# A tenth fast gate chunk, later turned tiles, and a new order around the convolution

## The diff under test

Chunk 10 of both feed-forward nets gets three seven-product pairs. Its inner product stays in `parts`, so chunk 9's tiles in `hT_hi` and `hT_lo`, which lie under it, are written in the down product's second quad, and the four `close` steps and `hidden` of chunk 10 stand in the down product's first two quads. Ahead of the convolution the statistics are computed in another order, the second token tile is scaled on VectorE and then transposed (before, it was multiplied by a diagonal matrix), and unit 0 of the first weights is split by VectorE. Behind the convolution GpSimd waits for the diagonal before it splits the last unit of the quad. Only the lines that move semaphore counts alone are left out.

```diff
--- before.py
+++ after.py
@@ -49,14 +49,14 @@
 RING = 4
 LAST = CCH - 1
 PE_WARM = 6
-TURN_WARM = 14
+TURN_WARM = 16
 PAIRED = 5
 SINGLE = TAPS - 2 * PAIRED
 LAST_PE = 17
 LAST_DVE = TAPS - LAST_PE
 
 TILE_ORDER = (0, 2, 3, 1)
-FAST_CHUNKS = range(1, FFC - 1)
+FAST_CHUNKS = range(1, FFC)
 RESCALED = ((4, 4), (0, 2), (2, 2))
 
 
...
...
...
@@ -489,6 +492,9 @@
 
             return hT[:, bass.ts(i, 4), t * P:(t + 1) * P].rearrange("p k (i b) -> p k i b", b=32)
 
+        def normed_rows(c):
+            return conv[:, 2 * c:2 * c + 2, :].rearrange("p k n -> p (k n)")
+
         def chain_bank(n):
 
             return 7 if n == LAST - 1 else 4 + n % 2
@@ -558,6 +564,8 @@
             def fetch_hidden(i, layer):
 
                 sp.wait_ge(hid_stored, i * 16 + (FFC * layer + 1) * 16)
+                if i == FFC - 1:
+                    sp.wait_ge(hT_lo_ready, 22 * layer + 20)
                 src = d_hid.rearrange("t (i a) (q n) -> q a (t i) n", a=32, n=P)
                 for quadrant in range(4):
                     dst = tok[32 * quadrant:32 * (quadrant + 1), 0:DA].rearrange("p (i n) -> p i n", n=P)
@@ -639,9 +647,11 @@
                 y = [(y_var_ready, 2 * e + t + 1, y_rs[:, t:t + 1], y_var[:, t, 1:2], y_rs_ready) for t in range(T)]
                 x_ = [(x_var_ready, 2 * e + t + 3, x_rs[:, t:t + 1], x_var[:, t, 1:2], x_rs_ready) for t in range(T)]
                 if e == 1:
-                    for root in (y[0], x_[0], y[1], x_[1]):
+                    for root in (y[0], y[1], x_[0], x_[1]):
                         inv_root(*root)
-                    for s in range(4):
+                    pool.wait_ge(rows_normed, 4)
+                    pool.wait_ge(lo_ready_pool, lo_pool_count(Q_PW1, 0))
+                    for s in range(1, 4):
                         split(Q_PW1, s)
                 else:
                     for root in y if e == 3 else y + x_:
@@ -706,6 +716,7 @@
             load_post(2)
             nc.gpsimd.memset(bias_rows[:].bitcast(F32), 0.0).then_inc(bias_cleared, 1)
             inv_root(cvar_ready, 1, crs[:], cvar[:, :, 1], crs_ready)
+            pool.wait_ge(crs_diag_ready, 1)
             split(Q_PW2, 3)
             norm_out(2)
             split_aside(Q_F1)
@@ -978,7 +989,9 @@
                         else:
                             for s in range(4):
                                 split(q, s)
-                                if j == 0 and c == 0 and s == 0:
+                                if j == 0 and c == 1 and s == 1:
+                                    for t in range(T):
+                                        act.wait_ge(hid_turned[t], FFC * layer + FFC)
                                     hi_hid(FFC - 2, 0)
                                     hi_hid(FFC - 2, 1)
                         if j == 0 and c == 0:
@@ -1012,16 +1025,14 @@
 
             square_y(1, 1, 0, (2, 3))
             split(Q_PW1, 0)
-            square_x(2, 0, range(4))
+            square_x(2, 0, (0, 1))
             square_y(1, 1, 1, (2, 3))
+            square_x(2, 0, (2, 3))
+            square_x(2, 1, (0,))
+            spread_rs(2, 0)
+            square_x(2, 1, (1, 2, 3))
+            hi_xc(0, range(8))
             split(Q_PW1, 1)
-            spread_rs(2, 0)
-            for c in range(4):
-                square_x(2, 1, (c,))
-                if c:
-                    hi_xc(0, (2 * c - 2, 2 * c - 1))
-            hi_xc(0, (6, 7))
-            spread_rs(2, 1)
             hi_xc(1, range(8))
             hi_xc(0, range(8, 12))
             split(Q_PW1, 2)
@@ -1419,13 +1430,13 @@
                 def hidden(i, t):
                     dve.wait_ge(silu_ready, i * 2 + (22 * layer + t + 1))
                     up = parts[:, 2 * t + 1, :] if i in FAST_CHUNKS else acc[:, private_bank(par, t, 1), :]
-                    nc.vector.scalar_tensor_tensor(inner(t), up, x_rs[:, t:t + 1],
+                    nc.vector.scalar_tensor_tensor(up if i == FFC - 1 else inner(t), up, x_rs[:, t:t + 1],
                                                    turned_inner(t), ALU.mult, ALU.mult).then_inc(hid_ready, 1)
 
                 def turn_hidden(i, t):
                     dve.wait_ge(hid_ready, i * 2 + (22 * layer + t + 1))
                     nc.vector.transpose(turned_inner(t),
-                                        inner(t)).then_inc(hid_turned[t], 1)
+                                        parts[:, 2 * t + 1, :] if i == FFC - 1 else inner(t)).then_inc(hid_turned[t], 1)
 
                 def lo_hid(i, t):
                     dve.wait_ge(hT_hi_ready, i * 2 + (22 * layer + t + 1))
@@ -1593,24 +1604,40 @@
                             a0, a1 = SUM_BATCHES[c]
                             k = 4 * (FAST_DOWN[1][0] + a0)
                             split(q, 0)
-                            if c:
+                            if c == 0:
+                                split(q, 1)
+                                split(q, 2)
+                            else:
                                 lo_batch(c - 1)
                             if c == 1:
-                                turn_hidden(FFC - 1, 0)
-                                turn_hidden(FFC - 1, 1)
+                                for t in range(T):
+                                    hidden(FFC - 1, t)
+                                for t in range(T):
+                                    turn_hidden(FFC - 1, t)
                             if c == 0:
+                                for h in range(2):
+                                    for t in range(T):
+                                        wait_sum(dve, t, gu0_ready, FFC + 11 * layer, qd - 1)
+                                        close(closing(layer, FFC - 2), par, parts, t, h)
+                                    if h == 0:
+                                        split(q, 3)
+                            dve.wait_ge(hT_lo_ready, 22 * layer + (18 if c < 2 else 20))
+                            dve.wait_ge(rows_lo_ready, rows + c + 1)
+                            join_rows(down_raw_sum[:], first_tiles(hT_hi, k, a1 - a0), first_tiles(hT_lo, k, a1 - a0), a1 - a0)
+                            if c:
+                                split(q, 1)
+                            sum_rows(down_raw_sum[:], a1 - a0, rows + c + 2)
+                            if c:
+                                split(q, 2)
+                            if c == 1:
+                                dve.wait_ge(sums_used, gate_sum(layer, FFC - 1, 3))
                                 lo_hid(FFC - 2, 0)
                                 lo_hid(FFC - 2, 1)
-                                dve.wait_ge(hT_lo_ready, 22 * layer + 20)
-                            dve.wait_ge(rows_lo_ready, rows + c + 1)
-                            join_rows(down_raw_sum[:], first_tiles(hT_hi, k, a1 - a0), first_tiles(hT_lo, k, a1 - a0), a1 - a0)
-                            split(q, 1)
-                            sum_rows(down_raw_sum[:], a1 - a0, rows + c + 2)
-                            split(q, 2)
                             if c == 3:
                                 lo_hid(FFC - 1, 0)
                                 lo_hid(FFC - 1, 1)
-                            split(q, 3)
+                            if c:
+                                split(q, 3)
                         elif c == FFC - 1:
                             split(q, 0)
                             split(q, 1)
@@ -1627,9 +1654,6 @@
                             split(q, 3)
                         else:
                             split_quad(q)
-                        if j == 0 and c == 0:
-                            hidden(FFC - 1, 0)
-                            hidden(FFC - 1, 1)
                         if j == 0 and c == len(SUM_BATCHES) - 1:
                             lo_batch(c)
                         if j == 1 and c == 0:
@@ -1663,12 +1687,21 @@
             mean_square(y_sums, y_var, 0, y_square(1, 0, 3) + 1, y_var_ready)
             gain_y(1, 1, 0, (3,))
             add_y(1, 1, 0, range(4))
-            mean_square(x_sums, x_var, 0, x_square(2, 0, 3) + 1, x_var_ready)
             gain_y(1, 1, 1, (2,))
             mean_square(y_sums, y_var, 1, y_square(1, 1, 3) + 1, y_var_ready)
             gain_y(1, 1, 1, (3,))
-            add_y(1, 1, 1, range(4))
+            add_y(1, 1, 1, (0,))
+            mean_square(x_sums, x_var, 0, x_square(2, 0, 3) + 1, x_var_ready)
+            add_y(1, 1, 1, (1, 2, 3))
+            dve.wait_ge(hi_ready, hi_count(Q_PW1, 0))
+            nc.vector.tensor_tensor(w_lo[:, 0, :], raw[:, 0, :], w_hi[:, 0, :], ALU.subtract).then_inc(lo_ready_pool, 1)
             mean_square(x_sums, x_var, 1, x_square(2, 1, 3) + 1, x_var_ready)
+            dve.wait_ge(units_used, used_count(Q_PW1 - 1, 3))
+            for c in range(4):
+                dve.wait_ge(x_rs_ready, 6)
+                dve.wait_ge(x_ready, added(2, 1, c))
+                nc.vector.tensor_scalar(normed_rows(c), x[:, 1, c * BANK:(c + 1) * BANK], x_rs[:, 1:2], None,
```

(18 more changed lines are left out.)

## The program it belongs to

```python
def conformer_conv_layer(x, ...):
    h = rms_norm(x, norm_pre)
    p = h @ w_pw1 + b_pw1
    g = p[..., :D_C] * sigmoid(p[..., D_C:])
    conv = causal_depthwise_conv(g, w_dw, width=31) + b_dw
    c = silu(layer_norm(conv, ln_g, ln_b))
    y = c @ w_pw2 + b_pw2
    return x + rms_norm(y, norm_post)

def swiglu_ffn(x, norm_pre, w_gate, w_up, w_down, norm_post):
    h = rms_norm(x, norm_pre)
    a = silu(h @ w_gate) * (h @ w_up)
    return x + rms_norm(a @ w_down, norm_post)
```

## Baseline

| | |
|---|---|
| median of 3 runs | 1957.16 us (1954.14 to 1958.0) |
| profiled execution, its own time and span | 1953.62 us, 1951.9 us |
| granted TensorE clock, mean | 0.999 |
| PE busy | 1935.0 us (99%) |
| DVE busy | 1630.3 us (84%) |
| ACT busy | 1114.5 us (57%) |
| POOL busy | 245.1 us (13%) |
| chain that ended last | PE 96%, DVE 1%, ACT 1%, issue 1% |
| `w_hi` of one unit on ACT, mean of 632 | 1.055 us |
| `w_lo` of one unit on DVE, mean of 546 | 1.219 us |

### Profiler output for the unedited kernel

One profiled execution on the slowest core, in us unless ns is written; L12 is line 12 of the kernel. 1 busy time (PEld: TensorE's weight loads), 2 busy tenths in 40 slices (PEclk: granted clock), 3 DMA queues, 4 the chain that ended last, 5 costly groups with the idle time before them and its releaser, 6 DMA issues.

```text
span 1951.9 us, 26355 instructions
## 1 busy us (share of the span) xinstructions
PE 1935.0 (99%) x9588; PEld 1643.2 (84%) x9588; DVE 1630.3 (84%) x2099; ACT 1114.5 (57%) x1429; POOL 245.1 (13%) x145
## 2 busy tenths in 40 slices
PE   9999999999999999999999999999999999999998
PEld 7898888888888888888899988788888888888886
DVE  5755479999999878788699996689999999698787
ACT  6544465555655545555778876465555555455454
POOL 1000000000000000000589950000000000000000
PEclk9999999999999999999999999999999999999999
DMA  9646557677777776666355545457777777866564
GB/s 337 232 142 193 183 181 218 209 230 230 235 233 232 248 224 208 208 193 213 136 192 176 186 139 194 162 192 223 235 235 226 216 226 231 269 202 215 192 213 155
DMA packets 136250, 408.11 MB, mean 209 GB/s; under 512 B 13570, under 2 KB 36738, under 8 KB 135618
## 3 DMA queue, kind: packets, MB, share of 16 engines
q1 hardware_dynamic: 134036, 396.83, 64.3%
q0 software_dynamic: 2096, 9.70, 1.3%
HBM read 392.84 MB, written 13.63 MB: 208 GB/s over the span
## 4 chain that ended last, share of the span: by engine, by line
PE 96%; DVE 1%; ACT 1%; issue 1%; DMA 0%; POOL 0%; SPq 0%; DVEq 0%; ACTq 0%; POOLq 0%
PE acc L1853 63%; PE acc L2047 7%; PE acc L2045 7%; PE acc L2046 7%; PE acc L1864 4%; PE acc L1866 4%; PE acc L1865 4%; PE acc L2215 0%; DMA raw<-in_units 0%; PE acc L1907 0%; DVE w_lo L1176 0%; ACT w_hi L735 0%; DVE x L1212 0%; PE acc L1905 0%; DVE conv L1798 0%
## 5 line engine op out<-in xcount | busy, mean ns | idle before, releaser
L735 ACT ACTIVATE w_hi<-raw 128x1024 fp32r<-128x1024 f32 x632 | 654.7, 1055 | 667.4 <-DVE raw L1454 307.9
L1176 DVE TENSOR_TENSOR w_lo<-raw,w_hi 128x1024 fp32r<-128x1024 f32 x546 | 651.9, 1219 | 176.3 <-ACT w_hi L735 174.8
L1853 PE MATMUL acc<-w_hi,xT_hi 128*128 128x512 f32 x1112 | 344.1, 391 | 2.0 <-DVE w_lo L1178 1.4
L1853 PE MATMUL acc<-w_lo,xT_hi 128*128 128x512 f32 x1112 | 342.7, 389 | 0.0
L1853 PE MATMUL acc<-w_hi,xT_lo 128*128 128x512 f32 x1112 | 342.4, 389 | 0.0
L1853 PEld LDWEIGHTS acc<-w_hi,xT_hi 128*128 128x128 f32 x1112 | 207.6, 188 | 47.5 <-issue 3.2
L1853 PEld LDWEIGHTS acc<-w_lo,xT_hi 128*128 128x128 f32 x1112 | 208.7, 188 | 43.6
L1853 PEld LDWEIGHTS acc<-w_hi,xT_lo 128*128 128x128 f32 x1112 | 208.7, 188 | 43.6
L1864 PE MATMUL acc<-xT_hi,w_hi 128*128 128x256 f32 x640 | 181.3, 283 | 0.0
L1866 PE MATMUL acc<-xT_hi,w_lo 128*128 128x256 f32 x640 | 181.1, 283 | 0.0
L1865 PE MATMUL acc<-xT_lo,w_hi 128*128 128x256 f32 x640 | 181.1, 283 | 0.0
(11 more groups left out here) (281 smaller groups left out, 3111.1 us busy)
## 6 DMA issues: line engine op xcount, KB each, us to landing
raw<-in_units SPq DMA_DIRECT2D x702, 512.0 KB, 4.3
hid_turned_blocks<-tok SPq DMA_DIRECT2D x22, 512.0 KB, 5.3
tok<-hid_turned_blocks SPq DMA_DIRECT2D x88, 128.0 KB, 5.3
gpost<-in_post POOLq DMA_DIRECT2D x4, 1024.0 KB, 6.8
x<-in_x POOLq DMA_DIRECT2D x4, 512.0 KB, 8.2
c_raw<-in_consts POOLq DMA_DIRECT2D x4, 512.0 KB, 7.2
out<-x SPq DMA_DIRECT2D x8, 256.0 KB, 2.8
xT_raw<-in_xT SPq DMA_DIRECT2D x3, 512.0 KB, 8.2
```

The lines of the kernel that those rows point to most:

```text
L735: nc.scalar.activation(w_hi[:, s, :], raw[:, s, :], ACT.Copy, scale=scale).then_inc(hi_ready, 1)
L1176: ins = nc.vector.tensor_tensor(w_lo[:, s, :], raw[:, s, :], w_hi[:, s, :], ALU.subtract)
L1853: last = mm(acc[:, 4 * par + 2 * t + h, :], xs, ws[:, s, h * BANK:(h + 1) * BANK], start=start and ws is w_hi and xs is xh, stop=stop and ...
```

## Measured

New time over old: 1.003, so close to no change.

The changed kernel takes 1961.08 us (median of 18 runs, 1958.31 to 1965.19) against 1955.41 us before (18 runs): ratio 1.003, 95% interval 1.0023 to 1.0036. It is slower. The two profiled executions lie 9.6 us apart (spans 1951.9 and 1961.5 us), more than the medians do; they are read here for where the time goes, the medians for how much.

A forecast was written before the change was run, and what follows sets the result against it. TensorE was taken to bound the kernel nearly everywhere; -4.1 (products), -2.0 (diagonal), -0.8 (ahead of the convolution) and +5.0 (opening waits) summed to -1.9 us, giving 1955.2 us, range 1951.0 to 1958.5.

The forecast's parts named there:

- the step: Down product's opening: VectorE's chain of some 15.9 us makes TensorE wait 2.3 to 2.7 us per layer, about 5.0 us.
- Chunk 10's products: Chunk 10, both layers: three seven-product pairs each drop 18 matmuls of 0.227 us, a gain of 4.1 us.
- The diagonal: Behind the convolution: with GpSimd's split held back, TensorE gets the diagonal about 2.0 us earlier.
- Ahead of the convolution: Second token tile: scaled rows come earlier and turn faster, but VectorE's low parts set the start; gain 0.8 us.
- the strongest way to the other side: Opening waits grow to 5 us per layer, convolution's order gains nothing: about 1961 us; chance of slower 0.07.

## Afterwards

### Why the prediction was wrong

**Main cause.** The change makes TensorE wait at the opening of each down product, because it lengthens the chain that leads to the second quad's weights: unit 2 of the first quad, four closes and a split, join and sums of the first rows, ScalarE's copy of those rows, and only then the next units. All of it stands behind raw weights that now arrive late. In the traces the two openings cost 7.2 us in layer 0 and 8.0 us in layer 1, more than all gains. Moving only the first row sums ahead of unit 2 and the closes, with the same work and with the weights nearly as late (1.5 us into the product, against 2.4), brought the kernel from 1.003 to 0.9979 of the time before (1950.42 us): about 10 us hung on that order.

**Where the step failed.** The prediction added up this chain, from the closes to the low part of the second quad's second unit, as 15.9 us, let it start together with the product, and so put the wait at 2.3 to 2.7 us per layer, about 5.0 us in all. The chain's length was right: 15.8 us from the first close to that low part in the changed kernel (715.12 to 730.96). Its start was wrong. The sum had no term for the arrival of the raw weights, and the closes began 4.6 us after the product (715.12 against 710.50) in layer 0 and 4.2 us after it (1719.90 against 1715.71) in layer 1. In layer 0 VectorE sat idle 4.39 us for unit 2's high part, and ScalarE in turn waited 5.14 us for the raw weights. So the first unit of the second quad, which by the prediction's own terms would have been ready 9.9 us into the product, ahead of its turn at 10.9, was waited for 3.66 us, and the second started 6.9 us late (6.5 in layer 1). The weights were late because VectorE split the last gate quad's unit 2 only behind the seven-product pair's sums, so that the next load into its slot went out 7.1 us ahead of the product in place of 11, and because it then took 9.4 us.

**What was left out: the gain load.** Making chunk 10 a fast chunk keeps `gpost` in use through its sums, so GpSimd's 1 MB load moved from 672.47 to 702.93 us, next to the late weight loads. With the load put off by nine quads, the changed kernel took 1958.1 us (1.0011): some 3 us of the loss. With the row sums moved ahead of the closes it mattered little: 1950.42 us with the load at the opening, 1948.96 with it put off, a difference within the intervals. In the kernel before, the load at the opening cost nothing (1956.45 us, 1.0002), but there the weights had been asked for some 5 us ahead of it.

**What was left out: the clock.** After two of the four waits in the openings TensorE ran at half clock for a few microseconds. In layer 0 the granted clock was 0.50 from 726 to 728 us, after TensorE had stood still from 721.5 to 725.2; the twelve matmuls of that unit took 1.6 us more than 2.73. The Trainium skill (TensorE: Matmul & The Clock Gate, Part 1) says that the array's clock is throttled by default and that activity releases it; the trace agrees, 0.50 after the wait and 1.00 again some 3 us later. In layer 0 the half clock cost nothing in the end: the next unit's low part was ready only at 730.96, and TensorE still waited 1.34 us for it. In layer 1 half clock followed the second wait, no wait came behind it, and the unit took 1.5 us longer: 6.5 us of late start and these 1.5 make up the 8.0. With the row sums first, the waits of 1.62 and 1.43 us left in the openings had a clock of 1.00 behind them.

**What was right.** Chunk 10's products: 18 fewer matmuls of 0.227 us, and layer 0's down product began 1.74 us earlier, where 2.05 was reckoned; in layer 1 only 0.37 us came, in part because TensorE waited 1.1 us in an earlier gate chunk, a wait that the kernel before does not have and whose cause stays open. The diagonal: the stretch with the convolution became 2.07 us shorter, 2.0 forecast; it took 0.48 us in place of 2.56 once GpSimd held its split back. The Trainium skill (GPSIMD Engine Reference, the row on SBUF interfaces in its table of figures) says that GpSimd shares them with VectorE and contends with VectorE instructions in a 2-port mode or with two SBUF inputs; the trace agrees that the two get in each other's way, 2.56 us beside the split and 0.48 without it, and does not show which of these cases it was. Ahead of the convolution 1.42 us came where 0.8 was granted, and VectorE's low parts set the start there, as forecast (a wait of 1.3 us). Put in alone, the part around the convolution took 1953.66 us (0.9982).

**Which way it ended.** The prediction named waits of 5 us per layer as the strongest way to the other side, with about 1961 us. That the total fits is luck: its sum was 3.9 us over a median of 1957.16 us, the measured one is 5.7 us over 1955.41; it let the convolution's order gain nothing, and the openings cost more.

### What to carry to other kernels

When work is moved to a place where another engine was several microseconds ahead, that slack is not a constant: look at when the buffers it lives on come free and which loads start then, for every buffer that the change holds longer. A chain that is summed up needs its start as a term of its own. In an in-order queue, put work whose inputs are ready ahead of work that waits for a transfer, above all when a second engine waits for its outcome. And a TensorE wait costs more than its length if the clock falls behind it and the next unit is there already, as in layer 1 here (1.5 us); where the next unit is late as well, as in layer 0, the slow stretch is hidden.

### What the runs showed of the hardware

The granted clock did not follow the length of one wait alone: in layer 1 of the changed kernel a wait of 3.23 us was followed by matmuls at the full pitch, and a second one of 2.86 us, 3 us after it, by half clock (0.50 from 1736 to 1738 us):

```profile
1729.98 0.70 PE L1886 MATMUL acc<-w_hi,hT_hi 128*128 128x512 f32 x2 [3.23 <-DVE w_lo L1187]
1730.51 0.61 PE L1886 MATMUL acc<-w_lo,hT_hi 128*128 128x512 f32 x2
...
1735.80 1.22 PE L1886 MATMUL acc<-w_hi,hT_hi 128*128 128x512 f32 x2 [2.86 <-DVE w_lo L1187]
1736.82 1.06 PE L1886 MATMUL acc<-w_lo,hT_hi 128*128 128x512 f32 x2
```

Nor did half clock need a long wait. In three of the five profiled executions with the new order around the convolution the clock also fell late in the convolution, after sixteen matmuls of one column each, with no wait above 0.36 us there: with the row sums first it was 0.50 from 1142 to 1144 us, and the next 34 matmuls took 9.27 us, against 7.58 in the kernel before, where it stayed at 1.00:

```profile
1141.62 7.58 PE L2215 MATMUL acc<-last_prod,ident 128*128 128x256 f32 x34
```

```profile
1140.44 9.27 PE L2257 MATMUL acc<-last_prod,ident 128*128 128x256 f32 x34
```

A 512 KB weight unit that was asked for just behind the fetch of a hidden block landed after about 7.6 us without the gain load beside it (702.22 to 709.84) and 9.4 us with it (703.43 to 712.89), where the median of all units is 4.2.
